# Suffix sums of tile n-2 before the gate product of tile n-1 in each prefix step of a chunked linear-attention block

**Profile.** The page is one execution under the profiler, slowest core; times in us unless marked ns, Lnnn a source line. Parts: engine busy times, 40 slices in busy tenths (PEclk is TensorE's granted clock), DMA queues, the critical chain, the costliest instruction groups (busy, mean ns, idle before and its releaser), DMA issues.

```text
span 400.4 us, 7205 instructions; the slowest of 8 cores (398.1 to 400.4 us)
## 1 busy us (share of the span) xinstructions
PE 387.1 (97%) x2731; PEld 353.3 (88%) x2731; DVE 284.2 (71%) x560; ACT 263.6 (66%) x525; POOL 0.4 (0%) x5
## 2 busy tenths in 40 slices
PE   4999999999999999999999999999999999999994
PEld 3887787798999999999789999999999998888883
DVE  2666975589898998988876886766767675644335
ACT  4787868799889888666655876647474656443214
POOL 0000000000000000000000000000000000000000
PEclk9999999999999999999999999999999999999998
DMA  7999930077637555115935477764757395876002
GB/s 210 314 288 290 339 146 0 2 251 248 239 137 232 153 217 159 54 34 174 306 123 156 138 232 258 214 210 144 218 157 228 117 304 205 267 210 203 3 2 106
DMA packets 21747, 72.93 MB, mean 182 GB/s; under 512 B 2416, under 2 KB 3408, under 8 KB 21712
## 3 DMA queue, kind: packets, MB, share of 16 engines
q1 hardware_dynamic: 21424, 72.07, 57.1%
q10 hardware_dynamic: 288, 0.39, 0.3%
HBM read 71.40 MB, written 1.05 MB: 181 GB/s over the span
## 4 chain that ended last, share of the span: by engine, by line
PE 77%; DMA 8%; DVE 7%; ACT 3%; issue 3%; SPq 1%; DVEq 0%; ACTq 0%
PE bank L1903 10%; PE bank L1904 10%; PE bank L1905 10%; PE bank L1952 5%; PE bank L1951 5%; PE bank L1950 5%; DMA raw<-w_in 4%; DMA raw_t<-own_tok 3%; PE bank L1480 3%; PE bank L1674 3%; PE bank L1676 3%; PE bank L1675 3%; PE bank L1482 3%; PE bank L1481 3%; DVE wl L995 1%
## 5 line engine op out<-in xcount | busy, mean ns | idle before, releaser
L995 DVE SCALAR_TENSOR_TENSOR wl<-raw,gains,wh 128x512 fp32r<-128x512 f32 (+1 forms) x127 | 92.0, 781 | 17.5 <-ACT wh L587 17.4
L587 ACT ACTIVATE wh<-raw,gains 128x512 fp32r<-128x512 f32 (+1 forms) x127 | 85.5, 739 | 18.8 <-DMA raw<-w_gu 8.0
L1903 PE MATMUL bank<-ht_hi,wh 128*128 128x256 f32 x352 | 97.5, 277 | 0.1
L1905 PE MATMUL bank<-ht_hi,wl 128*128 128x256 f32 x352 | 97.2, 276 | 0.0
L1904 PE MATMUL bank<-ht_lo,wh 128*128 128x256 f32 x352 | 97.2, 276 | 0.0
L1903 PEld LDWEIGHTS bank<-ht_hi,wh 128*128 128x128 f32 x352 | 66.1, 188 | 0.5 <-issue 0.5
L1904 PEld LDWEIGHTS bank<-ht_lo,wh 128*128 128x128 f32 x352 | 66.1, 188 | 0.0
L1905 PEld LDWEIGHTS bank<-ht_hi,wl 128*128 128x128 f32 x352 | 66.1, 188 | 0.0
L993 DVE TENSOR_TENSOR wl<-raw,wh 128x1024 fp32r<-128x1024 f32 x22 | 26.7, 1224 | 20.2 <-ACT wh L585 20.0
L585 ACT ACTIVATE wh<-raw 128x1024 fp32r<-128x1024 f32 x22 | 23.0, 1059 | 25.4 <-PE bank L1952 17.8
L1480 PE MATMUL bank<-kz_hi,p_hi 128*128 128x272 f32 x120 | 36.0, 300 | 0.1
(11 more groups left out here) (244 smaller groups left out, 784.8 us busy)
## 6 DMA issues: line engine op xcount, KB each, us to landing
raw<-w_gu SPq DMA_DIRECT2D x44, 512.0 KB, 5.3
raw<-w_down SPq DMA_DIRECT2D x22, 512.0 KB, 4.9
raw_t<-pre_tok SPq DMA_DIRECT2D x16, 512.0 KB, 5.0
raw_f<-pre_feat SPq DMA_DIRECT2D x15, 512.0 KB, 6.9
raw<-w_in SPq DMA_DIRECT2D x14, 512.0 KB, 9.3
raw<-w_out SPq DMA_DIRECT2D x8, 512.0 KB, 5.4
home<-w_in SPq DMA_DIRECT2D x4, 512.0 KB, 11.8
home<-w_kz SPq DMA_DIRECT2D x4, 272.0 KB, 10.9
```

Source lines behind the costliest of these rows:

```text
L587: e = act.activation(hi[:, o:o + w], src[:, o:o + w], ACT.Copy, scale=g)
L995: e = dve.scalar_tensor_tensor(out=lo[:, c], in0=src[:, c], scalar=g, in1=hi[:, c].bitcast(F32), op0=ALU.mult, op1=ALU.subtract)
L1903: pe.matmul(out, w_hi, hi, start=k == 0 and m % 2 == 0, stop=False)
L1905: e = pe.matmul(out, w_lo, hi, start=False, stop=k == KT - 1 and m % 2 == 1)
```

**Starting point.**

| | before |
|---|---|
| median time, slowest core | 403.26 us |
| span of the profiled execution (its own time was not kept) | 400.4 us |
| spans of the eight cores | 398.1 to 400.4 us |
| TensorE busy | 387.1 us, 97% |
| VectorE busy | 284.2 us, 71% |
| ScalarE busy | 263.6 us, 66% |

**Computes.**

```python
log_a = log_sigmoid(z_g @ w_gla_gate + b_gla_gate) / 16
...
def gla_chunk_recurrence(q, k, v, log_a):
    ...
    G = jnp.cumsum(log_a, axis=2)             # within a chunk of 64
    G_tot = G[:, :, -1]
    k_dec = kc * jnp.exp(G_tot[:, :, None] - G)
    dS = jnp.einsum('bnthk,bnthv->nbhkv', k_dec, vc)
    a_chunk = jnp.exp(G_tot).transpose(1, 0, 2, 3)
    def step(S, inp):
        a_c, dS_c = inp
        S = a_c[..., None] * S + dS_c
        return S, S
    _, S_all = lax.scan(step, S0, (a_chunk, dS))
    return jnp.einsum('bnthk,nbhkv->bnthv', qc, S_all)
```

**Modification.** On ScalarE `decays(n - 2)` moves ahead of `gate(n - 1)`, on VectorE `decayed_k(n - 2)` ahead of `log_gate(n - 1)`, and on TensorE `suffix(n - 2)` ahead of `gate(n - 1)`. In step 2 `decayed_k` thereby also comes ahead of `turned_z`.

```diff
--- before.py
+++ after.py
@@ -826,10 +826,10 @@
         for j in range(PRE):
             n = j + TILES
             evac_kz(n)
+            if j >= 2:
+                decays(n - 2)
             if j >= 1:
                 gate(n - 1)
-            if j >= 2:
-                decays(n - 2)
             if j == 0:
                 prep_root(n + 2)
                 prep_hi(n + 3)
@@ -1260,17 +1260,16 @@
         for j in range(PRE):
             n = j + TILES
             parts_z(n)
+            if j >= 2:
+                decayed_k(n - 2)
             if j >= 1:
                 log_gate(n - 1)
 
                 if j <= FILL:
                     turned_z(n)
                     if j == 2:
-                        decayed_k(n - 2)
                         att_mean()
                     prep_lo(n + 3)
-            if j > 2:
-                decayed_k(n - 2)
             if j > FILL or j == 0:
                 turned_z(n)
             if j == 0 or FILL < j < PRE - 2:
@@ -1740,10 +1739,10 @@
         for j in range(PRE):
             n = j + TILES
             kz(n, n - 1 if j else None)
+            if j >= 2:
+                suffix(n - 2)
             if j >= 1:
                 gate(n - 1)
-            if j >= 2:
-                suffix(n - 2)
             if j == 2:
 
                 pe.wait_ge(att_sq, TILES)
```

**Effect.** The edit cost 1.2% of the run time.

The changed kernel took 408.99 us (median of four runs) against 403.0 us before (with a fourth run of it, 402.75 us, beside the three that gave 403.26). One of the four was disturbed, with one die at a lower granted clock; the three others took 406.37, 407.98 and 410.00 us, and by them the kernel takes 1.0125 times as long as before, 95% interval 1.0092 to 1.0157. That is slower, as forecast, and inside the forecast range of 403.8 to 409.8 us.

A forecast was written before the change was run, and what follows sets the result against it. The prediction took TensorE's own work plus its waits to bound the prefix steps, with only the waits changing. Its terms, 5.1 + 0.5 - 0.8 = 4.8 us, less a little, gave 407.4 us, range 403.8 to 409.8.

The forecast's parts named there:

- The log gate ends 1.3 us later, and a step pays what exceeds its slack: VectorE: decayed keys (1.30 us) ahead of the log gate; TensorE idles almost 1.3 us in tight steps, little at 1.17 slack.
- its slack of 1.17 us: In one step before the change, the log gate ended at 144.37 and the turn of z came at 145.54.
- Five stalls in the steps behind VectorE's extra work, two neighbours sharing one: 5.1 us.: TensorE stalls of about 1.2 us following loop steps 4, 7, 8, 10 and 12; two neighbours share one; counted 5.1 us.
- the one read for the prediction: The turn of z that started at 112.29 before the change, already held by 0.27 us for the log gate.
- The lead isn't kept, since VectorE waits for p_hi.: VectorE's lead after a stall doesn't last: it waits five times for p_hi, made by ScalarE after TensorE's outer products.
- the forecast's other way, one stall paid once: VectorE's lead is kept: one stall of about 1.2 us, gate's waits vanish, about 402.9 us; not slower.
- The start of the outer products costs 0.5 us.: The loop step that starts TensorE's outer products adds 0.5 us.
- The gate product loses its waits for z_t, 0.8 us.: On TensorE, with the suffix sums ahead of it, the gate product loses up to 0.8 us of waiting for z_t.

**Why the prediction was right, and by which sizes it was off.**

The changed kernel took 1.0125 times as long as before, 5.0 us more, where 4.8 us, less a little, were forecast. The main cause: on VectorE the three operations of the decayed keys, 1.3 us, stand ahead of the log gate, and the kernel holds TensorE's turn of the next z, which writes the same PSUM bank, until the log gate has read it. The load for that turn was held 8.0 us in all on core 7, against 0.9 us before. VectorE's order alone took 407.44 us (before, in the same runs: 402.0), and with VectorE's order put back alone the kernel took 400.74 us. With the turned z in another bank, and every order as in the change, it took 401.2 us; the same move on the kernel before gave 402.14 us, against 402.91 us in the same runs.

That a wait guards the bank rather than the address is what the Trainium skill asks for ("PSUM — Partial Sum Buffer", section "PSUM bank collisions raise a hardware error"): semaphores by bank and quadrant (32 partitions), also where columns differ. The traces agree as far as they go: the turned z and the gate product use different columns, the kernel waits all the same, and moving one of them to another bank takes away the wait ahead of the turn. No run here let the two engines meet in one bank.

- **The log gate ends 1.3 us later, and a step pays what exceeds its slack**, the time from the end of its log gate to the next turn of z. Right. The tight steps gave waits of 1.65, 1.69, 1.46, 1.17 and 1.19 us. With the old order in just those steps and one neighbour the kernel took 402.57 us, and the loop (from the first to the last turn of z) was 4.0 us shorter than with the whole change. Of the seven steps that kept the new order four paid nothing and three paid 0.67, 0.50 and 0.50 us, within 0.06 us of what 1.3 us exceeds the slack that they have with VectorE's order put back (0.68, 0.86 and 0.85 us). The forecast had read its slack of 1.17 us in the kernel before; the new order on TensorE and ScalarE had left 0.85 us of it.
- **Five stalls in the steps behind VectorE's extra work, two neighbours sharing one: 5.1 us.** Right in kind, a little small: these five grew from 0.27 us at the one read for the prediction to 1.69, 1.46, 0.33, 1.17 and 1.19 us, so by 5.6 us, since the four others had not been held before. (Four stalls of 1.2 us are 4.8 us; the forecast didn't say where its other 0.3 us came from.)
- **The lead isn't kept, since VectorE waits for p_hi.** Right that it isn't kept: long stalls came back four times after the first, so the forecast's other way, one stall paid once, fell. (Its 402.9 us doesn't follow from its terms either: 403.26 + 1.2 - 0.8 = 403.7 us.) The path was named only in part. VectorE's waits for p_hi hardly grew, from 3.2 us in 5 waits to 3.6 us in 6; those for the turn of z, which VectorE copies, grew from 1.5 us in 3 waits to 4.4 us in 6. After a stall VectorE ran ahead and soon waited for TensorE's next turns.
- **The start of the outer products costs 0.5 us.** Right as a net: the turn ahead of it was held 1.65 us instead of 0.28, and the 0.9 us for which the first outer product's load had waited for the low part of the decayed keys went away.
- **The gate product loses its waits for z_t, 0.8 us.** The waits went, but this is the step that was mis-sized: 0.8 us was forecast for what the moves on TensorE and ScalarE bring, and they brought more. Alone they gave 0.41% (0.13 to 0.68%; medians 400.74 and 402.0 us) and a loop shorter by 1.4 us on core 7 (1.1 to 1.6 us over the cores), and that with 0.5 us more wait at the turn of z (1.4 us against 0.9). The forecast saw only the waits of the gate product and not that the products behind it run at another pace in the new order. From the first of the small products (gate and suffix) to the next k and z product, with the outer products between, a step without waits took 3.38 us in the old order on TensorE, whether VectorE's order was old or new, and 3.29 or 3.30 us in the new one.

The sum closes on core 7: the turn's waits grew by 7.1 us; less 0.8 at the gate product, 0.9 at the first outer product, and 12 steps of about 0.08 us = 1.0, leaves 4.4 us, and the loop grew by 4.3 us. The prediction's 4.8 us had the five stalls 0.5 us too small, left out 0.2 us of wait after loop step 3, and left out the 1.0 us of pace. The ratio of 1.0125 is 5.0 us, a little more than the loop's 4.3 us; the medians of the two dies' core spans grew by 5.5 us (399.1 to 404.6) and 4.5 us (399.3 to 403.8). The rest lies within what single cores vary by from one execution to the next, and was not traced further.

What stays open is how much of the gain of 0.41% is ScalarE's and how much TensorE's: the two were not tried apart.

**What to carry to other kernels.**

Where two engines hand a bank back and forth, look for the instruction that frees it, and at how long the next user has been waiting: putting 1.3 us ahead of that instruction cost nothing in some steps and more than 1.1 us in others, and only the slack of each step told which. Read the slack in the order in which everything else will stand, as the other moves shift it. If such an order is wanted, give the next user a bank of its own: here that took the loss away (401.2 us instead of 408.99).

**What was not expected of the hardware.**

**The outer products ran at another pace when the two small products ahead of them were swapped.** The 24 outer products behind the small ones ran a little closer together when the gate product was the last of these than when the suffix product was. In core 7's groups from 88 us on to the loop's end, before (the suffix product last), mean ns of one in the last number:

```profile
L1674 PE MATMUL bank<-kd_hi,x_hi 128*128 128x256 f32 x96 | 29.0, 302 | 0.5 <-DVE stat L1148 0.5
...
L1675 PE MATMUL bank<-kd_lo,x_hi 128*128 128x256 f32 x96 | 26.9, 280 | 0.0
L1676 PE MATMUL bank<-kd_hi,x_lo 128*128 128x256 f32 x96 | 26.9, 280 | 0.0
```

and after (the gate product last):

```profile
L1673 PE MATMUL bank<-kd_hi,x_hi 128*128 128x256 f32 x97 | 27.1, 279 | 0.0
L1675 PE MATMUL bank<-kd_hi,x_lo 128*128 128x256 f32 x96 | 26.6, 277 | 0.0
L1674 PE MATMUL bank<-kd_lo,x_hi 128*128 128x256 f32 x96 | 26.5, 276 | 0.0
...
L1630 PE MATMUL bank<-gate_w,z_t 96*128 96x256 f32 x13 | 6.1, 471 | 0.0
```

The same from the starts of the first small product and of the next k and z product, with 24 outer products between, core 7, timeline, before (150.66 - 147.28 = 3.38 us):

```profile
147.28 0.28 PE L1631 MATMUL bank<-gate_w,z_t 96*128 96x256 f32 x1
...
150.66 0.29 PE L1480 MATMUL bank<-kz_hi,p_hi 128*128 128x272 f32 x1
```

and with VectorE's order put back, so that only the order on TensorE and ScalarE is new (148.61 - 145.31 = 3.30 us):

```profile
145.31 0.59 PE L1654 MATMUL bank<-u,cst 128*128 128x256 f32 x2
...
148.61 0.29 PE L1480 MATMUL bank<-kz_hi,p_hi 128*128 128x272 f32 x1
```

The long record (471 ns) falls to whichever product follows the suffix product; 3 to 4 ns for each of the others come on top. From the second such step on, the interval is 3.38 or 3.39 us in eight of ten steps before, 3.38 us in all ten with VectorE's order alone changed, and 3.29 or 3.30 us in all ten after. ScalarE's order changed together with TensorE's in all runs, so the two are not told apart, and why the pace changes is not explained here.

**One core ran its feed-forward part 4% slower at a full granted clock.** In the profiled execution after the change, core 6 started 172 matmuls where core 7 started 179, in the same 20 us, both at a granted clock of 1.00 and busy throughout. Core 6, then core 7, by windows (us, busy us and instructions of each engine, granted clock, DMA share, GB/s):

```profile
257.00:277.00 20.00, 20.00 (x172) 20.00 (x172) 12.23 (x19) 9.85 (x16) 0.00 (x0) 1.00 0.68 211
```

```profile
257.00:277.00 20.00, 20.00 (x179) 20.00 (x178) 12.99 (x20) 11.64 (x20) 0.00 (x0) 1.00 0.62 194
```

Over this part that is 4.2 us (first products of line 1902 from 217.1 to 341.9 us, against 216.7 to 337.3), nearly all of core 6's lag of 4.5 us. No wait explains it: DMA moved about as much on both. In none of the other profiled executions did a core run these products so: their mean record was 277 ns on every core, and 281 ns on this one. Single cores that lag by 5 to 6 us are in runs of the kernel before too (404.6 and 405.6 us among cores near 399), but without a trace that says where. So this one says nothing of the change.
